# A turned router product, a fourth tile that runs ahead, and modulation units that load first at the layer boundary

**Profile.** The page is one execution under the profiler, slowest core; times in us unless marked ns, Lnnn a source line. Parts: engine busy times, 40 slices in busy tenths (PEclk is TensorE's granted clock), DMA queues, the critical chain, the costliest instruction groups (busy, mean ns, idle before and its releaser), DMA issues. The chain is left out here.

```text
span 1822.8 us, 69666 instructions
## 1 busy us (share of the span) xinstructions
PE 1624.9 (89%) x27885; PEld 1289.1 (71%) x27885; DVE 829.4 (45%) x2593; ACT 572.0 (31%) x2234; POOL 388.4 (21%) x2149
## 2 busy tenths in 40 slices
PE   6999988986999999888869999889599998998895
PEld 3554456456999989888735454655389998998885
DVE  2299767243323333232244996852623332323233
ACT  2200245324455432221131003552354544221211
POOL 1200000001333324242210000000123342433332
PEclk9999999997999999999979999999799999999998
DMA  9356640236999999999980512220589999999993
GB/s 348 127 184 231 231 173 1 104 107 263 405 409 409 409 409 409 409 409 402 365 315 7 178 58 90 119 93 24 201 332 410 409 409 409 409 409 409 409 408 127
DMA packets 146721, 502.58 MB, mean 276 GB/s; under 512 B 6217, under 2 KB 6642, under 8 KB 146578
## 3 DMA queue, kind: packets, MB, share of 16 engines
q1 hardware_dynamic: 142288, 488.96, 68.9%
q0 software_dynamic: 3264, 10.88, 1.8%
q10 hardware_dynamic: 1026, 1.25, 0.2%
HBM read 494.76 MB, written 6.31 MB: 275 GB/s over the span
## 5 line engine op out<-in xcount | busy, mean ns | idle before, releaser
L912 PE MATMUL ps<-v_sb,weight_ring 128*64 128x80 f32 x16384 | 589.0, 234 | 55.9 <-DMA weight_ring<-in_w_gate_dram 20.2
L912 PEld LDWEIGHTS ps<-v_sb,weight_ring 128*64 128x64 f32 x16384 | 576.8, 138 | 66.9 <-DMA weight_ring<-in_w_gate_dram 24.3
L929 PE MATMUL ps<-v_sb,weight_ring 128*64 128x80 f32 x8192 | 295.2, 233 | 33.7 <-DVE v_sb L1631 20.0
L929 PEld LDWEIGHTS ps<-v_sb,weight_ring 128*64 128x64 f32 x8192 | 286.8, 137 | 42.1 <-DVE v_sb L1631 25.1
L687 PE MATMUL ps<-mix,weight_ring 128*128 128x128 f32 (+1 forms) x976 | 270.0, 438 | 2.1 <-ACT mix L1016 1.2
L1185 ACT ACTIVATE v_sb<-mix 128x8 f32 x1536 | 187.2, 205 | 227.0 <-PE ps L912 146.4
L1657 DVE TENSOR_TENSOR qk<-qk,v_sb 128x8 f32 x1520 | 212.6, 195 | 90.5 <-issue 89.7
L1780 POOL COPY v_sb<-mix 128x8 f32 x1024 | 142.9, 197 | 487.5 <-PE ps L912 430.2
L1793 POOL TENSOR_TENSOR qk<-qk,v_sb 128x8 f32 x1040 | 198.4, 232 | 182.6 <-DVE v_sb L1646 179.3
L687 PEld LDWEIGHTS ps<-mix,weight_ring 128*128 128x128 f32 x976 | 147.9, 193 | 121.9 <-issue 119.0
L1390 DVE SCALAR_TENSOR_TENSOR weight_ring<-u_gate,conv_cols,weight_ring 128x655 f32<-128x655 f32 x240 | 195.3, 896 | 0.0
(11 more groups left out here) (191 smaller groups left out, 1216.5 us busy)
## 6 DMA issues: line engine op xcount, KB each, us to landing
weight_ring<-in_w_down_dram SPq DMA_DIRECT2D x64, 2048.0 KB, 23.9
weight_ring<-in_w_gate_dram SPq DMA_DIRECT2D x48, 2048.0 KB, 20.9
weight_ring<-in_w_up_dram SPq DMA_DIRECT2D x48, 2048.0 KB, 23.8
weight_ring<-in_w_mod_dram SPq DMA_DIRECT2D x24, 2048.0 KB, 9.3
weight_ring<-in_w_in_dram SPq DMA_DIRECT2D x10, 2048.0 KB, 8.4
spare<-in_w_gate_dram SPq DMA_DIRECT2D x32, 512.0 KB, 10.5
weight_ring<-in_w_out_dram SPq DMA_DIRECT2D x4, 2048.0 KB, 9.3
rope_sb<-in_w_gate_dram SPq DMA_DIRECT2D x16, 512.0 KB, 11.3
```

Source lines behind the costliest of these rows:

```text
L912: last = nc.tensor.matmul(ps[c * HALF:(c + 1) * HALF, 2 * (i % 2) + f // BLK, f % BLK * CAP:(f % BLK + 1) * CAP], w[:, kk, o:o + HALF], pi ...
L929: last = nc.tensor.matmul(ps[c * HALF:(c + 1) * HALF, 4 + d // BLK, d % BLK * CAP:(d % BLK + 1) * CAP], w[:, kk, o:o + HALF], hid[:, k, :] ...
```

**Timings so far.**

- time, median of 3 runs: 1824.03 us (1822.21 to 1824.89)
- the profiled execution: time, span: 1824.63 us, 1822.8 us
- TensorE matmul busy: 1624.9 us (89%)
- VectorE busy: 829.4 us (45%)
- ScalarE busy: 572.0 us (31%)
- GpSimd busy: 388.4 us (21%)
- DMA: 502.58 MB, mean 276 GB/s

**Computes.**

```python
def expert_choice(h, w_router, w_gate, w_up, w_down):
    B, T, D = h.shape
    C = EC_FACTOR * T // N_EXPERTS
    aff = jax.nn.softmax(jnp.einsum('btd,de->bte', h, w_router).astype(jnp.float32), axis=-1)
    gsel, idx = lax.top_k(aff.transpose(0, 2, 1), C)
    xs = jax.vmap(lambda hb, ib: hb[ib])(h, idx)
    hid = jax.nn.silu(jnp.einsum('becd,edf->becf', xs, w_gate)) * jnp.einsum('becd,edf->becf', xs, w_up)
    ye = jnp.einsum('becf,efd->becd', hid, w_down) * gsel[..., None].astype(h.dtype)
    return jax.vmap(lambda yb, ib: jnp.zeros((T, D), yb.dtype).at[ib.reshape(-1)].add(yb.reshape(-1, D)))(ye, idx)

def trunk_layer(x, cvec, ...):
    sh1, sc1, g1, sh2, sc2, g2 = modulation(cvec, w_mod, b_mod)    # silu(cvec) @ w_mod + b_mod
    h = rms_norm(x, norm1_g) * (1 + sc1) + sh1
    z = h @ w_in
    ...                                                            # conv module, attention -> mix
    x = x + g1 * (mix @ w_out)
    h2 = rms_norm(x, norm2_g) * (1 + sc2) + sh2
    x = x + g2 * expert_choice(h2, w_router, w_gate, w_up, w_down)
```

**Change tried.**

- The router's product is turned: the weights are the stationary side, 32 columns wide (16 experts and zeros), the tile's 128 tokens are the moving side, and the eight chunks of `D` go to four strips of the array in turn (`logit_strips`). ScalarE copies the four partial sums from PSUM (`copy_strips`), and one product with a matrix of ones and zeros (`strip_sum`) adds them and turns them back (`logits`).
- The order of the router stage is new on TensorE, ScalarE and VectorE: the fourth tile's transposes, product and affinities come between single chunks of the last output tile. The context tile comes after three rounds of the search, where it came after one.
- For expert 0 the last group of picked columns is gathered by GpSimd in place of ScalarE.
- At the boundary, modulation units 0 and 1 are loaded ahead of the projection units and multiplied ahead of the transposes; units 2 and 3 are loaded behind the projection units and multiplied behind projection blocks 0 and 1.
- In the attention loop the transposes of a finished tile go ahead of the last head's value product, where they went behind it.
- The router's weights are loaded one layer at a time into a buffer cleared at the start.

```diff
 
+        def strip_bank(i):
+
+            return 6 if i < 2 else 3
+
         def tokens(t):
...
 
+        def pick_groups(e, low):
+
+            last = CAP - PICK_LOAD
+            starts = range(0, CAP, PICK_LOAD)
+            return [at for at in starts if low == (at < PICK_SPLIT or (e == 0 and at == last))]
+
         def picked_row(j, pick):
...
                 first, units = MOD_EARLY[l], len(MOD_LIST[l])
-                for u in range(2 if l == 0 else 0):
+                for u in range(2):
+                    if l > 0:
+                        sp.wait_ge(*expert_used.at(l - 1, 6 * (EXPERTS - 1) + 3 + u))
                     mod_unit(l, u)
...
                             mod_unit(l, u)
-                for u in range(first if l > 0 else 0):
+                for u in range(2, first if l > 0 else 0):
                     sp.wait_ge(*expert_used.at(l - 1, 6 * (EXPERTS - 1) + 3 + u))
...
                     col = MOD_COLS * (mod_region(l, group) * BLK + b)
-                    last = nc.tensor.matmul(ps[:, 7, col:col + MOD_COLS], mod_rows[:, tokens(b)], pair_sum[:],
+                    last = nc.tensor.matmul(ps[:, 7, col:col + MOD_COLS], mod_rows[:, tokens(b)], pair_sum,
                                             start=True, stop=True)
...
 
+                if l > 0 and n < 2:
+                    modulation_rows(l, n + 2)
                 if l > 0 and n == EARLY_BLOCKS:
...
                 else:
-                    modulation_rows(l, 0)
+                    for u in range(2):
+                        modulation_rows(l, u)
                     for t in range(3):
...
                     for t in range(3, TILES):
-                        modulation_rows(l, t - 2)
                         transpose_back(l, t)
                         rstd_row(l, t - 2)
-                    modulation_rows(l, 3)
                     for t in range(TILES - 2, TILES):
...
                 def o_transposes(t):
+                    if t + 1 < TILES:
+                        pe.wait_ge(*a_col_ready.at(l, (t + 1) * H + 3))
                     pe.wait_ge(*o_normed.at(l, t + 1))
...
                         scores(s + 2)
+                    if s > H and s % H == 3:
+                        o_transposes(s // H - 1)
                     if s > 0:
                         values(s - 1)
-                    if s > H and s % H == 3:
-                        o_transposes(s // H - 1)
                     transposes(s)
...
                     if i >= 2:
-                        pe.wait_ge(*aff_copied.at(l, (1, 2, 4)[i - 2]))
+                        pe.wait_ge(*h2_unit_ready.at(l, i))
                     nc.tensor.matmul(ps[:, 7, 2 * P:3 * P], rstd[:, TILES:TILES + 1].to_broadcast([P, P]), ident[:],
...
 
-                def logits(i):
+                def logit_strips(i):
+                    if i == 0:
+                        pe.wait_ge(*router_loaded.at(l, 1))
                     pe.wait_ge(*h2_lo_ready.at(l, i + 1))
                     pe.wait_ge(*h2_hi_ready.at(l, i + 1))
+                    if i == 1:
+                        pe.wait_ge(*r_exp_ready.at(l, i))
+                    for k in range(KD):
+                        c = k % 4
+                        last = nc.tensor.matmul(ps[c * STRIP:(c + 1) * STRIP, strip_bank(i), P:2 * P], router[:, k, :],
+                                                mix[:, k, tokens(OUT_TILES[i])], start=(k < 4), stop=(k >= 4))
+                    last.then_inc(strips_done.sem, 1)
+
+                def logits(i):
+                    pe.wait_ge(*strips_copied.at(l, i + 1))
                     if i > 0:
                         pe.wait_ge(*r_exp_ready.at(l, i))
-                    for k in range(KD):
-                        last = nc.tensor.matmul(ps[:, 6, 0:EXPERTS], mix[:, k, tokens(OUT_TILES[i])], router[:, l, k, :],
-                                                start=(k == 0), stop=(k == KD - 1))
-                    last.then_inc(logits_done.sem, 1)
+                    nc.tensor.matmul(ps[:, 6, 0:EXPERTS], logit_rows, strip_sum[:], start=True, stop=True)\
+                      .then_inc(logits_done.sem, 1)
 
...
                     pe.wait_ge(*aff_ready.at(l, i + 1))
-                    if i > 0:
+                    if i == 0:
+                        pe.wait_ge(*x2_ready.at(l, TILES - 1))
+                    else:
                         pe.wait_ge(*aff_copied.at(l, i))
-                    nc.tensor.transpose(ps[0:EXPERTS, 7, 0:P], aff[:], ident[:]).then_inc(aff_transposed.sem, 1)
+                    nc.tensor.transpose(ps[0:EXPERTS, 2, 0:P], aff[:], ident[:]).then_inc(aff_transposed.sem, 1)
 
...
                 out_tile(2, 0, KD)
+                logit_strips(0)
+                x2_transposes(1)
                 logits(0)
-                x2_transposes(1)
                 rstd2_row(1)
                 out_tile(3, 0, KD)
+                logit_strips(1)
+                x2_transposes(2)
                 logits(1)
+                rstd2_row(2)
+                out_tile(4, 0, 1)
                 aff_transpose(0)
-                x2_transposes(2)
-                rstd2_row(2)
-
-                out_tile(4, 0, 4)
+                x2_transposes(3)
+                out_tile(4, 1, 2)
+                logit_strips(2)
+                rstd2_row(3)
+                aff_transpose(1)
+                out_tile(4, 2, 3)
                 logits(2)
-                aff_transpose(1)
-                x2_transposes(3)
-                rstd2_row(3)
-                out_tile(4, 4, 6)
+                out_tile(4, 3, 4)
+                logit_strips(3)
+                aff_transpose(2)
                 logits(3)
-                aff_transpose(2)
-                out_tile(4, 6, 7)
+                out_tile(4, 4, 5)
                 aff_transpose(3)
-                out_tile(4, 7, KD)
+                out_tile(4, 5, KD)
                 x2_transposes(4)
                 rstd2_row(4)
+                logit_strips(4)
                 logits(4)
...
 
+                def copy_strips(i):
+                    act.wait_ge(*strips_done.at(l, i + 1))
+                    nc.scalar.activation(logit_rows, ps[:, strip_bank(i), P:2 * P], ACT.Copy).then_inc(strips_copied.sem, 1)
+
                 def router_exp(i):
...
                 h2_hi(0)
-                for i in range(1, TILES - 1):
-                    square2(i)
-                    router_exp(i - 1)
-                    keep_x2(i)
-                    h2_hi(i)
-                router_exp(TILES - 2)
-                square2(TILES - 1)
-                keep_x2(TILES - 1)
-                h2_hi(TILES - 1)
-                router_exp(TILES - 1)
-
+                square2(1)
+                copy_strips(0)
+                keep_x2(1)
+                router_exp(0)
+                h2_hi(1)
+                square2(2)
+                copy_strips(1)
+                keep_x2(2)
+                square2(3)
+                router_exp(1)
+                h2_hi(2)
+                keep_x2(3)
+                copy_strips(2)
+                h2_hi(3)
+                router_exp(2)
+                copy_strips(3)
+                router_exp(3)
+                square2(4)
+                keep_x2(4)
+                h2_hi(4)
+                copy_strips(4)
+                router_exp(4)
 
...
 
-                    for at in range(PICK_SPLIT, CAP, PICK_LOAD):
+                    for at in pick_groups(e, False):
                         if e == 0:
...
                     dve.wait_ge(*aff_transposed.at(l, i + 1))
-                    nc.vector.tensor_copy(aff_t[:, tokens(OUT_TILES[i])], ps[0:EXPERTS, 7, 0:P])\
+                    nc.vector.tensor_copy(aff_t[:, tokens(OUT_TILES[i])], ps[0:EXPERTS, 2, 0:P])\
                       .then_inc(aff_copied.sem, 1)
...
 
-                last = TILES - 1
                 x2(0)
...
                 x2(1)
-                for i in range(last):
-                    h2_lo(i)
-                    if i + 1 < last:
-                        mean_square(i + 1)
-                    if i + 2 < last:
-                        x2(i + 2)
-                    if i > 0:
-                        take_aff(i - 1)
-                    router_max(i)
-                    affinity(i)
-                take_aff(last - 1)
-
-                top_latent(0, 1)
-                x2(last)
-                top_latent(1, 2)
-                mean_square(last)
-                top_latent(2, 3)
-                h2_lo(last)
-                top_latent(3, 5)
-                router_max(last)
+                h2_lo(0)
+                mean_square(1)
+                x2(2)
+                router_max(0)
+                affinity(0)
+                h2_lo(1)
+                mean_square(2)
+                x2(3)
+                router_max(1)
+                take_aff(0)
+                h2_lo(2)
+                mean_square(3)
+                affinity(1)
+                h2_lo(3)
+                take_aff(1)
+                router_max(2)
```

(48 more changed lines are left out.)

**Effect.** The kernel now needs 0.99% less time.

The changed kernel takes 1807.26 us (median of 4 runs, 1805.03 to 1810.83), the kernel before beside it 1824.46 (1822.21 to 1830.53). The ratio is 0.9901, with a 95% interval of 0.9876 to 0.9926: 17.2 us less by the medians. The profiled executions took 1824.63 and 1809.46 us, 15.2 us apart. Times of one kernel go with the mean granted TensorE clock of the execution: in 34 executions timed beside the experiments the kernel before took 1821.9 to 1826.5 us at 0.969 of full speed or more, and 1828.6 to 1830.5 at 0.968 or less.

What follows compares the result with a forecast made beforehand. The prediction took the start of VectorE's top-8 rounds, set by the fourth tile, to bound the expert loop's start. Router 5.5 us a layer, 11 in all, boundary 1.5, attention 0.5: 13 us less, 1811 us, range 1804 to 1819.

Steps and rivals of the forecast that it cites:

- 5 for the order: Router stage: fourth tile's transposes ahead of most of the last output tile start the search rounds about 5 us earlier.
- 0.5 for the product: Router stage: turned product shorter on PE with four strips side by side, despite an added ACT copy and product; 0.5 us.
- 0.8 for the picks: End of the router stage: the last pick group leaves ACT for GpSimd; 0.8 us a layer.
- less 0.5: In the search rounds: some 0.5 us a layer lost to a wait for the context tile.
- That the start of the rounds decides: Router stage: expert loop starts when VectorE's gapless top-8 rounds are through, so what counts is when the fourth tile is done.
- The attention transposes: Attention loop: the moved transposes of finished tiles were taken at 0.5 us.
- The boundary: Between layers: transposes start near 917.5, two products of 1.92 us now stand between projection blocks; net 1.5 us gained.
- The prediction's slower side: Boundary: second unit lands late, its product holds the transposes, waits eat the router's gain; 1829 us, chance of slower 0.04.

**Why the prediction was right, and where its sum was not.**

**The main cause.** The router stage gives the most: from the end of the first residual add to the first product of the expert loop the changed kernel takes 84.36 and 84.32 us in the two layers, where the kernel before takes 90.44 and 90.38. That is 12.1 us of the 15.1 between the two profiled executions (17.2 by the medians). With the changed router stage alone the stretch takes 84.36 and 84.30 us, so boundary and attention have no part in it; that kernel takes 1817.21 us, 7.4 below the 1824.62 of the kernel before, and the kernel with all but the router stage takes 1819.19, 5.4 below. The prediction had 11 us for this stage, 13 in all, and 1811 us; measured are 1807.26. Its own terms for a layer (5 for the order, 0.5 for the product, 0.8 for the picks, less 0.5) add up to 5.8 us and not to the 5.5 that it went on with. That the stage came out near 11 us is in part luck: the prediction overrated the new order and underrated the turned product.

**That the start of the rounds decides** was right. VectorE works without a gap through the rounds (the searches for the picked tokens) of the kernel before, and the expert loop starts about 3 us behind the start of the last one. The rounds start 13.2 us behind the fourth tile's residual add in the changed kernel and 18.8 behind in the kernel before, 5.6 us earlier; the prediction had 5 for the order and 0.5 for the product.

**The split between the order and the turned product is the step that failed.** The prediction gave the order 5 us to the start of the rounds and the product 0.5. With the new order and the product not turned the rounds start 15.3 us behind the fourth tile's residual add where it was 18.8, 3.5 us earlier and not 5, and the rounds then take longer. The runs give, per layer, on the stretch from the first residual add to the loop:

| kernel | stretch, us (layers 0, 1) | less than before |
|---|---|---|
| before | 90.44, 90.38 | |
| new order, product not turned | 88.70, 88.64 | 1.7 |
| old order, product turned | 87.60, 87.60 | 2.8 |
| both | 84.36, 84.32 | 6.1 |

Moving the last group of picks to GpSimd is in all three changed rows and counts twice in a sum of the middle two, so the two parts together give at least 1.5 us more than both alone. In the new order turning the product is worth 4.3 us a layer, not 0.5. The prediction looked at the product as one step of the chain, a copy and a sum longer and four strips shorter. Three places were missed:

- In TensorE's program the first tile's product stands ahead of the fourth tile's output projection, and the timelines show them in that order: from the first to the fourth residual add the stage takes 44.34 us with the product turned (in either order) and 45.13 without, 0.8 us.
- In the new order the third tile's product stands between the fourth tile's transposes and its norm row, and then comes the fourth tile's own. Each takes 0.65 us instead of 1.9. The rounds start 13.2 us behind the add with the product turned and 15.3 without, 2.1 us.
- The context tile's product falls into the rounds, where TensorE has only that tile's short steps to do and runs at the half clock, 1.2 GHz: in the changed kernel 0.50 is granted from 405 to 412 us. It was so in the kernel before (3.56 us at a granted clock of 0.50), but there VectorE had two search rounds between the tile's scaling and its maximum and didn't wait. The new order leaves one round, about 2.2 us. The straight product takes 3.57 us there and the turned one 1.08, with a copy of 0.28 and a sum of 0.61 behind it. VectorE waits 2.27 us for the one and 0.83 for the other; from the first search to the last it is 25.26 and 23.81 us, and 23.09 before. So the new order alone gives 2.2 us of its gain back in the rounds, and 0.7 with the product turned; the prediction had 0.5 for that wait.

The Trainium skill, page "TensorEngine Tiling (Array Packing)", section "When to Use Tiling", names this swap with fourfold column tiling for a moving side of 32 columns (here it is 16), and its section "PSUM Bottleneck" warns that the copy out of PSUM may then count. The trace agrees with both: 1.90 us fall to 0.65, and the copy with its hand-over is in the chain. By the Trainium skill, page "TensorE: Matmul & The Clock Gate", section "What's actually happening", the throttled state is the default and activity releases it; the granted clock of 0.50 in the thin end of this stage agrees.

**The pick group**, the last picked columns of the first expert moved from ScalarE to GpSimd, was predicted at 0.8 us a layer and gave 0.4: from the start of the last search to the loop it takes 2.99 us where it took 3.43. ScalarE's last group now sets the start, ending at 420.5, and GpSimd's ends at 420.3.

**The attention transposes** were taken at 0.5 us in all, which was too small. TensorE waited 0.78 us for ScalarE's copy of a finished tile, once a tile; with the transposes ahead of the value product that wait is gone, and the tiles stand 15.29 us apart where they were 16.11 apart. With this part alone the kernel took 1819.86 us against 1824.96, ratio 0.9962 (0.9947 to 0.9977); in the changed kernel's profile the two stretches that hold the attention are 3.4 us shorter together. The row was in the trace, and no term of the sum was read from it.

**The boundary** was predicted at 1.5 us net, by transposes 5.4 us earlier and two products of 1.92 us between projection blocks. In the changed kernel's profile the transposes start 0.15 us behind VectorE's last add where it was 6.0, the fourth block ends 2.2 us earlier relative to that add, and both terms are there. But it isn't firm: in three other kernels with the same boundary the fourth block ended 63.7, 65.7 and 65.8 us behind the add, against 62.5 in the changed kernel and 64.6 to 65.6 in the four with the boundary of before. In the two late ones TensorE stood for 4.33 and 3.9 us in the middle of the first product, with no wait shown, and went on at the half clock. The prediction's slower side, a held product that eats the boundary's gain, did occur there, but not by the cause that it named, weights that land late. In both, a packet of 16 KB on a DMA queue of the kind "instruction" landed 1.5 and 1.4 us before TensorE went on, as it did before the end of every other such gap of over 1 us (27 in eight profiled kernels). In the changed kernel and in the fourth with this boundary such a packet landed 1.6 and 1.4 us before the second product, in a gap between the two products that the profile puts down to the weights. So the boundary's gain most likely hangs on how many of TensorE's instructions are there when the loop ends. The two late kernels have the straight product and the other two the turned one; what sets the place of the break was not tried.

**What stays open.** The parts timed by themselves, the router stage (7.4 us by the medians) and all the rest (5.4), give 12.8 us, and the whole 17.2; the intervals of the ratios are wide enough for that (0.9946 to 0.9973 and 0.9953 to 0.9981, against 0.9876 to 0.9926). One reason is seen in the traces: the end of the attention, from the fourth tile's transposes to the last's, took 12.8 us in both layers of the kernel before, 13.2 and 14.7 in the changed kernel, and 16.5 and 16.1 with the router stage alone, where the granted clock was 0.51 for 10 us of layer 0. Executions of one kernel differ in this: with the router stage alone the four at a mean granted clock of 0.970 or more took 1813.49 to 1816.16 us, and the six at 0.963 to 0.969 took 1816.10 to 1823.78. What brings the lower clock on in one execution and not in another is open.

**What to carry to other kernels.**

In a stage of short hand-overs, price a small product at every place where it stands in the engine's queue and at the clock that its stretch has: one of 1.9 us cost 4.3 us a layer here. When two parts of a change meet in one queue, time each without the other before dividing the gain; each alone was worth less than its share. A wait of an engine that recurs once a tile, even of 0.8 us, is worth a look at what could run in it.

**What the runs showed of the hardware that was not expected.**

- Eight products of 128 by 128 with 16 moving columns (16 instructions) take 1.90 us at a granted clock of 1.00 and 3.57 at 0.50; turned, in four strips of 32 columns with 128 moving ones, they take 0.65 and 1.08.
- At the boundary TensorE stood for 4.33 and 3.9 us in the middle of a product in two of the four profiled kernels with the new boundary, with no wait shown, while the DMA engines were fully busy (shares of 1.0). All 27 such gaps of over 1 us in the eight profiled kernels end 1.3 to 1.6 us behind the landing of a 16 KB packet on a DMA queue of the kind "instruction"; the other 25 stand within 34 us of the start of an expert loop.
- The granted clock at the end of the attention differed between two kernels that do the same work there in the same order (0.51 over 10 us of layer 0 in one, 0.91 in the other); the stretch took 16.5 us in the one and 12.8 in the other.
